# Router work of six tiles placed between the attention heads of the short tiles

**Profile.** One profiled execution on the slowest core, in us unless ns is written; L12 is line 12 of the kernel. 1 busy time (PEld: TensorE's weight loads), 2 busy tenths in 40 slices (PEclk: granted clock), 3 DMA queues, 4 the chain that ended last, 5 costly groups with the idle time before them and its releaser, 6 DMA issues.

```text
span 1097.7 us, 14769 instructions
## 1 busy us (share of the span) xinstructions
PE 993.2 (90%) x5380; PEld 671.5 (61%) x5380; DVE 416.1 (38%) x934; ACT 328.9 (30%) x803; POOL 145.7 (13%) x284
## 2 busy tenths in 40 slices
PE   5999999999988999999998963999999999999940
PEld 3565446455645655555554663888887888878830
DVE  2132053656654655455554245311111111111147
ACT  2233107455544644343332110111111111111115
POOL 2010003011053000000000001101001010010055
PEclk9999999999999999999999965899999999999985
DMA  9508000002005001011111363499999999999367
GB/s 346 128 1 315 11 0 1 1 20 68 1 19 204 9 1 39 1 40 39 39 39 39 134 260 120 154 340 351 341 346 346 327 352 327 345 358 340 147 215 284
DMA packets 59185, 176.95 MB, mean 161 GB/s; under 512 B 14720, under 2 KB 18176, under 8 KB 50944
## 3 DMA queue, kind: packets, MB, share of 16 engines
q1 hardware_dynamic: 51936, 159.54, 39.6%
q0 software_dynamic: 7200, 16.79, 4.6%
HBM read 151.14 MB, written 33.55 MB: 168 GB/s over the span
## 4 chain that ended last, share of the span: by engine, by line
PE 74%; issue 14%; DVE 4%; ACT 3%; DMA 3%; POOL 2%; SPq 0%; POOLq 0%; DVEq 0%; ACTq 0%
PE ps L975 21%; PE ps L599 12%; PE ps L986 10%; PE ps L602 8%; PE ps L573 6%; PE ps L883 5%; PE ps L827 2%; PE ps L790 2%; PE ps L914 1%; PE ps L853 1%; DMA mem<-in_w_in 1%; POOL mem L2032 1%; DMA expert_rows<-mem 1%; PE ps L694 1%; PE ps L683 1%
## 5 line engine op out<-in xcount | busy, mean ns | idle before, releaser
L975 PEld LDWEIGHTS ps<-mem 128*128 128x128 f32 x2048 | 236.5, 194 | 16.1 <-issue 16.1
L975 PE MATMUL ps<-mem 128*128 128x128 f32 x2048 | 236.8, 277 | 0.9 <-DVE mem L1845 0.9
L573 PE MATMUL ps<-ident,mem 128*128 128x128 f32 (+1 forms) x848 | 123.9, 280 | 19.4 <-DVE mem L1397 7.8
L573 PEld LDWEIGHTS ps<-ident,mem 128*128 128x128 f32 (+1 forms) x848 | 100.8, 142 | 64.1 <-issue 48.4
L599 PE MATMUL ps<-mem 128*128 128x512 f32 (+2 forms) x384 | 132.1, 503 | 4.8 <-ACT mem L1034 2.5
L883 PE MATMUL ps<-mem 128*128 128x512 f32 x256 | 119.4, 602 | 4.0 <-ACT mem L1280 3.6
L986 PE MATMUL ps<-mem 128*128 128x512 f32 x256 | 115.7, 595 | 0.0
L599 PEld LDWEIGHTS ps<-mem 128*128 128x128 f32 x384 | 72.9, 192 | 58.7 <-issue 51.4
L1257 ACT ACTIVATE mem<-ps,nmx 128x512 f32<-128x512 f32 (+3 forms) x96 | 55.0, 576 | 132.4 <-DVE nmx L1650 70.8
L1850 DVE TENSOR_TENSOR mem<-mem,ps 128x256 f32<-128x256 f32 x32 | 13.5, 421 | 201.6 <-PE ps L975 201.6
L602 PE MATMUL ps<-mem 128*128 128x512 f32 x192 | 83.4, 592 | 0.0
(11 more groups left out here) (322 smaller groups left out, 1023.5 us busy)
## 6 DMA issues: line engine op xcount, KB each, us to landing
mem<-in_w_gate SPq DMA_DIRECT2D x32, 1024.0 KB, 6.6
mem<-in_w_up SPq DMA_DIRECT2D x32, 1024.0 KB, 8.7
mem<-in_w_down SPq DMA_DIRECT2D x32, 1024.0 KB, 10.5
expert_rows<-mem SPq DMA_DIRECT2D x64, 256.0 KB, 3.2
mem<-in_x SPq DMA_DIRECT2D x16, 512.0 KB, 5.3
expert_rows<-mem SPq DMA_DIRECT2D x16, 512.0 KB, 5.5
mem<-in_w_in SPq DMA_DIRECT2D x2, 2048.0 KB, 13.5
mem<-in_w_out SPq DMA_DIRECT2D x1, 4096.0 KB, 13.4
```

The costliest lines, as they stand in the source:

```text
L573: return pe.transpose(out, in_, IDENT[0:n, 0:n])
L975: ins = pe.matmul(ps[2 + 2 * u + g][:, m * P:(m + 1) * P], WGU[w][:, g, k, m * P:(m + 1) * P], XGT[u][:, k, :], start=(k == 0), stop=(k == ...
```

**Starting point.**

| what | us |
|---|---|
| median of 3 runs | 1100.45 (1099.34 to 1101.19) |
| the profiled execution, its time | 1099.53 |
| its span | 1097.7 |
| TensorE busy | 993.2 (90%) |
| VectorE busy | 416.1 (38%) |
| ScalarE busy | 328.9 (30%) |

**Task.**

```python
    def block(args):
        qn, qr, idx = args
        s = (jnp.einsum('bqhd,bkhd->bhqk', qn, k_nope) +
             jnp.einsum('bqhr,bkr->bhqk', qr, k_rope)).astype(jnp.float32) * scale
        ...
        p = jax.nn.softmax(s, axis=-1).astype(v.dtype)
        return jnp.einsum('bhqk,bkhd->bqhd', p, v)
...
        x = x + jnp.concatenate([y_m, y_r, y_a], axis=-1) @ w_out[l]
        x = x + hier_moe(rmsnorm(x, norm2_g[l]), w_group[l], b_group[l], w_expert[l], b_expert[l],
                         w_gate[l], w_up[l], w_down[l])
...
def hier_moe(x, w_grp, b_grp, w_exp, b_exp, w_gate, w_up, w_down):
    t = x.reshape(T, D)
    grp_p = jax.nn.softmax((t @ w_grp + b_grp).astype(jnp.float32), axis=-1)
    g_val, g_idx = lax.top_k(grp_p, 1)
    exp_logits = (t @ w_exp + b_exp).astype(jnp.float32).reshape(T, N_GROUPS, EXPERTS_PER_GROUP)
    ...
```

**Modification.** The transposes of tile j move to the end of step `ROUTE_AT[j]`, its router products to the end of the step after: six tiles inside the steps 34 to 62, the seventh at 68, the eighth behind the loop as before. The first six use banks 1 and 3, which the short heads leave free, and bank 1 for the router's result; their transposed rows lie in columns of the keys' buffer that short heads don't read, in four buffers. TensorE's product over the squares moves from ahead of the transposes of the probabilities to the end of its step, for all tiles. VectorE takes the due pieces of a step in the reverse order of tiles.

```diff
--- before.py
+++ after.py
@@ -135,7 +135,9 @@
 
         XNOFF = (19456, 23552, 18432, 22528, 17408, 21504, 19456, 23552)
         X2N = [at(o, 1024) for o in XNOFF]
-        X2NT = [at(R3 + 1024 * j, 1024).rearrange("p (k n) -> p k n", k=KD) for j in range(2)]
+        ROUTED = 6
+        X2NT = [[at(1024 * (2 * (j % 4) + h) + 512 if j < ROUTED else R3 + 1024 * (j % 2) + 512 * h, 512).rearrange("p (k n) -> p k n", k=4)
+                 for h in range(2)] for j in range(NT)]
 
         WOFF = (0, 16384, R2, R3)
         WGU = [at(o, 4096).rearrange("p (g k n) -> p g k n", g=2, k=KD) for o in WOFF]
@@ -396,7 +398,14 @@
         DUE = {"squares": 2, "scale": 3, "half0": (4, 5, 6), "add0": 6, "half1": (7, 8, 9), "add1": 9, "sumsq2": 10, "norm2": 11}
 
         DUE_LAST = {"squares": 2, "scale": 3, "half0": (4,), "add0": 4, "half1": (5,), "add1": 5, "sumsq2": 6, "norm2": 7}
-        LAST = N + NT + 1
+        LAST = N + NT
+        ROUTE_AT = (34, 37, 40, 45, 53, 61, N + 4)
+
+        def turn_bank(j, h):
+            return 1 + 2 * h if j < ROUTED else 2 * (j % 2) + h
+
+        def router_bank(j):
+            return 1 if j < ROUTED else 4 + j % 2
 
         def out_bank(t, b):
             return 6 if t == NT - 1 and b == 1 else 7
@@ -887,8 +896,6 @@
 
             def between(n):
                 for t, off in due(n):
-                    if off == plan(t)["squares"]:
-                        squares(t)
                     for b in range(2):
                         if off in plan(t)[f"half{b}"]:
                             parts = ((0, 1, 2), (3, 4, 5), (6, 7)) if t < NT - 1 else (tuple(range(KD)),)
@@ -897,21 +904,21 @@
 
             def x2n_turn(j):
                 pe.wait_ge(x2n_ready, j + 1)
+                if 1 <= j <= ROUTED:
+                    pe.wait_ge(r_sb, j)
                 for h in range(2):
-                    if j >= 2:
-                        pe.wait_ge(x2nt_act if h == 0 else x2nt_dve, j - 1)
+                    if 1 <= j <= ROUTED:
+                        pe.wait_ge(x2nt_act if h == 0 else x2nt_dve, j)
                     for q in range(4):
                         k = 4 * h + q
-                        ins = turn(ps[2 * (j % 2) + h][:, q * P:(q + 1) * P], X2N[j][:, k * P:(k + 1) * P])
+                        ins = turn(ps[turn_bank(j, h)][:, q * P:(q + 1) * P], X2N[j][:, k * P:(k + 1) * P])
                     ins.then_inc(x2nt_ps, 1)
 
             def router(j):
                 pe.wait_ge(x2nt_act, j + 1)
                 pe.wait_ge(x2nt_dve, j + 1)
-                if j >= 2:
-                    pe.wait_ge(r_sb, j - 1)
                 for k in range(KD):
-                    ins = pe.matmul(ps[4 + j % 2][:, 0:36], X2NT[j % 2][:, k, :], WR[:, k * 36:(k + 1) * 36],
+                    ins = pe.matmul(ps[router_bank(j)][:, 0:36], X2NT[j][k // 4][:, k % 4, :], WR[:, k * 36:(k + 1) * 36],
                                     start=(k == 0), stop=(k == KD - 1))
                 ins.then_inc(r_ps, 1)
 
@@ -937,10 +944,13 @@
                     kbs = ATT[2 * m][0] + 1
                     values(m, (kbs + 1) // 2, kbs)
 
-                if N + 1 <= n <= N + NT - 1:
-                    x2n_turn(n - N - 1)
-                if N + 2 <= n <= N + NT:
-                    router(n - N - 2)
+                if n in ROUTE_AT:
+                    x2n_turn(ROUTE_AT.index(n))
+                if n - 1 in ROUTE_AT:
+                    router(ROUTE_AT.index(n - 1))
+                for t, off in due(n):
+                    if off == plan(t)["squares"]:
+                        squares(t)
             x2n_turn(NT - 1)
             router(NT - 1)
 
@@ -1286,9 +1296,9 @@
 
             def turn_evac(j):
                 act.wait_ge(x2nt_ps, 2 * j + 1)
-                if j >= 2:
-                    act.wait_ge(r_ps, j - 1)
-                act.activation(X2NT[j % 2][:, 0:4, :], ps[2 * (j % 2)][:, :].rearrange("p (k n) -> p k n", k=4), ACT.Copy).then_inc(x2nt_act, 1)
+                if 4 <= j < ROUTED:
+                    act.wait_ge(r_ps, j - 3)
+                act.activation(X2NT[j][0], ps[turn_bank(j, 0)][:, :].rearrange("p (k n) -> p k n", k=4), ACT.Copy).then_inc(x2nt_act, 1)
 
             def square_pair(m):
                 t, p = m // 4, m % 4
@@ -1310,8 +1320,8 @@
                 if n in EVAC_AT:
                     square_pair(EVAC_AT[n])
                 between(n)
-                if N + 1 <= n <= N + NT - 1:
-                    turn_evac(n - N - 1)
+                if n in ROUTE_AT:
+                    turn_evac(ROUTE_AT.index(n))
             turn_evac(NT - 1)
 
             act.wait_ge(rt_a, 1)
@@ -1683,7 +1693,7 @@
                 dve.tensor_tensor(X2[:, i, s], ps[out_bank(t, b)][:, :], XR[t % 2][:, s], ALU.add).then_inc(x2_half if b == 0 else x2_ready, 1)
 
             def between(n):
-                for t, off in due(n):
+                for t, off in reversed(due(n)):
                     if off == plan(t)["scale"]:
                         dve.wait_ge(ya_rstd, t + 1)
                         y = YAT[t % 2].rearrange("p (k n) -> p k n", k=4)
@@ -1709,14 +1719,14 @@
 
             def turn_evac(j):
                 dve.wait_ge(x2nt_ps, 2 * j + 2)
-                if j >= 2:
-                    dve.wait_ge(r_ps, j - 1)
-                dve.tensor_copy(X2NT[j % 2][:, 4:8, :], ps[2 * (j % 2) + 1][:, :].rearrange("p (k n) -> p k n", k=4)).then_inc(x2nt_dve, 1)
+                if 4 <= j < ROUTED:
+                    dve.wait_ge(r_ps, j - 3)
+                dve.tensor_copy(X2NT[j][1], ps[turn_bank(j, 1)][:, :].rearrange("p (k n) -> p k n", k=4)).then_inc(x2nt_dve, 1)
 
             def router_evac(j):
                 i = ORDER[j]
                 dve.wait_ge(r_ps, j + 1)
-                dve.tensor_tensor(LG[:, i * 36:(i + 1) * 36], ps[4 + j % 2][:, 0:36], BRT[:, :], ALU.add).then_inc(r_sb, 1)
+                dve.tensor_tensor(LG[:, i * 36:(i + 1) * 36], ps[router_bank(j)][:, 0:36], BRT[:, :], ALU.add).then_inc(r_sb, 1)
 
             row_max(0)
             qt_evac(NT - 1)
@@ -1730,10 +1740,10 @@
                 if n < N:
                     probs_evac(n)
                 between(n)
-                if N + 1 <= n <= N + NT - 1:
-                    turn_evac(n - N - 1)
-                if N + 2 <= n <= N + NT:
-                    router_evac(n - N - 2)
+                if n in ROUTE_AT:
+                    turn_evac(ROUTE_AT.index(n))
+                if n - 1 in ROUTE_AT:
+                    router_evac(ROUTE_AT.index(n - 1))
             turn_evac(NT - 1)
             router_evac(NT - 1)
             dve.wait_ge(r_sb, NT)
```

**Outcome.** New time over old: 1.0037, so close to no change.

The changed kernel took 1103.38 us (median of 20 runs, 1100.11 to 1107.03), the kernel before 1099.19 us (20 runs, 1096.94 to 1101.39): a ratio of 1.0037, 95% interval 1.0029 to 1.0046. It is 4.2 us slower, a small effect but one whose interval lies above 1. The forecast was 1098.0 with a range up to 1101.5.

The account below looks back on a forecast made before the run. TensorE was taken as the bound in attention and its tail, so only idle time counts: 8.7 - 4.6 (10.9 won against 15.5 moved in) - 2.5 + 0.8 = 2.4 us less. Likeliest 1098.0 us, range 1094.5 to 1101.5.

Parts of the forecast that it names:

- The tail loses 10.9 us and gets 2.5 us of half clock back: Tail: last transposes ready at 631.5 instead of 642.40 us, 10.9 us won; half clock after the gaps costs 2.5 us.
- 8.7 us were said to fill the time until the last projection starts: Tail before the change: 8.7 us of row transposes and router work fill the time until the last projection at 614.88.
- 8.7 us of the 13.0 us of waits in the heads go away: Heads: the later product over the squares covers most of GpSimd's lag, removing 8.7 of 13.0 us of TensorE's waits.
- The clock's 0.8 us: Heads: 0.8 us comes back from half clock at the gap at 587 us.
- 1.4 + 1.5 + 2.0 + 2.0 us for the four short tiles: Heads, short tiles: waits expected to go, which with 1.8 us for the first tile make the 8.7 us.
- The stated way to be slower: VectorE's and ScalarE's chain, carrying moved copies, gives back at most 4 us of waits: about 3 us more, 1103.5; slower 0.12.

**Why the prediction was wrong.**

**The outcome.** The change made the kernel 4.2 us slower (1103.38 against 1099.19 us) and was forecast to make it faster (1098.0 us, 2.4 less than the 1100.45 known then). The main cause is the move of six tiles' transposes and router products, 15.5 us of TensorE's work, out of the tail. There it had filled the time that the last tile's chain of scale, projection and second norm needs anyway, so taking it out gave only 7.2 us back; in the heads TensorE was busy, so putting it in cost 15.1 us. Both are from the trace of a kernel with the move alone, which took 1106.40 us, 7.5 more than before. In its tail TensorE waits 8.7 us where it had waited 1.5, and the projection's 16 products behind the longest wait took 9.88 us at half clock instead of 7.11. The change's reordering worked the other way: alone it took the kernel to 1094.51 us, 4.4 less. Sum of the two parts: 7.5 - 4.4 = 3.1; the whole change cost 4.2, and the difference of 1.1 is within what these medians can tell.

**"The tail loses 10.9 us and gets 2.5 us of half clock back": right.** The forecast was 8.4 us less, the trace shows 8.5. After the change the last tile's chain is bare: TensorE waited 0.88 us ahead of the product over the squares, 2.61 ahead of the last projection (together 3.5, forecast as 3.6), 2.92 ahead of the last transposes. The projection's 16 products took 9.86 us instead of 7.11 behind the wait of 2.61 us, and over their first 3.5 us the granted clock was 0.50, its lower level, 1.2 GHz. The page "TensorE: Matmul & The Clock Gate" of the Trainium skill says in its Part 1 that an idle TensorE is held at 1.2 GHz and that activity releases it to 2.4; the trace agrees, with 9.86 against 7.11 us for the same 16 products. One reading beside the sum was off: of the router work, 8.7 us were said to fill the time until the last projection starts, but ahead of it stand three tiles' transposes and two tiles' router products, 3 x 0.87 + 2 x 1.71 = 6.0 us.

**"8.7 us of the 13.0 us of waits in the heads go away": this step failed.** The heads were to take 15.5 us of moved work for 6.8 us more, and 6.0 with 0.8 of clock given back; their stage grew by 13.7 us. From the first scores to the last projection products of the short tiles, all of TensorE's waits (the 13.0 us and 2.1 for copies of ScalarE) went from 15.1 to 11.5 us in the changed kernel, 3.6 less and not 8.7. With the reordering alone, where nothing else moved, they went to 12.3 us, 2.8 less: 1.7 over the short tiles (8.5 to 6.8), 1.1 over the long ones (6.6 to 5.5). The clock's 0.8 us did not come back either: the six projection products behind the last head's wait took 4.39 us, where they had taken 4.47 (2.81 with the reordering alone), and a new stretch at half clock cost 1.5 us.

**What was read wrongly.** The prediction counted 1.4 + 1.5 + 2.0 + 2.0 us for the four short tiles, as if rstd would be ready that much earlier once TensorE no longer waited for the sum of squares. But ScalarE works through its list in order, and the next head's exponential stands ahead of the probabilities' copy and of rstd; it starts only when VectorE has the row maximum of scores that TensorE has just finished. The rows of the changed kernel show the chain: scores (L836), maximum (L1657), exponential (L1267), copy (L1280), 1.7 us of an older tile's sum of squares (L1293 and the three short pieces behind it), and only then the two functions that give rstd, the tile's scale factor (L1289, L1290), for which the projection (L892) waits, though their input from TensorE (L875) was there 1.9 us before the first of them started.

```profile
540.78 0.89 PE L836 MATMUL ps<-mem 96*128 96x384 f32 x2
...
542.05 0.56 DVE L1657 TENSOR_REDUCE nmx<-ps 128x1 f32<-128x384 f32 x1
542.64 0.58 ACT L1267 ACTIVATE mem<-ps,nmx 128x384 f32<-128x384 f32 x1 [3.08 <-DVE nmx L1657]
...
542.91 0.39 PE L875 MATMUL ps<-mem,ones 128*128 128x128 f32 x2
...
543.21 0.48 ACT L1280 ACTIVATE mem<-ps 128x384 f32<-128x384 f32 x1
...
543.58 1.05 ACT L1293 ACTIVATE junk<-mem 128x1024 bf16<-128x1024 f32 x1
...
545.20 0.35 ACT L1289 ACTIVATE mem<-ps,epsc 128x128 f32<-128x128 f32 x1
545.58 0.31 ACT L1290 ACTIVATE mem<-mem 128x128 f32<-128x128 f32 x1
...
546.03 2.81 PE L892 MATMUL ps<-mem 128*128 128x512 f32 x6 [1.11 <-ACT mem L1290]
```

The same page of the Trainium skill, in "Architectural detail: the array is 16× 32×32, not 1× 128×128", calls ScalarE's queue strictly first in, first out; the rows agree. That this order was the block is shown by reversing it in the changed kernel, so that rstd goes ahead of the older tile's sum of squares: the waits for rstd over the short tiles fell from 4.2 to 0.3 us and the kernel from 1103.38 to 1097.04 us.

**The moved work met almost none of the waits.** The waits of the short tiles stand in steps 35 and 36, 42 and 44, 50 and 52, 58 and 60; the pieces went into steps 34 and 35, 37 and 38, 40 and 41, 45 and 46, 53 and 54, 61 and 62. In the kernel with the move alone TensorE's waits over the short tiles were still 3.5 + 2.7 + 0.6 = 6.8 of 8.5 us, and its heads grew by 15.1 us. In the changed kernel the new stretch at half clock stood behind the first tile's router (granted clock 0.79 at 507 to 515 us): scores 1.92 us instead of 1.02, the projection's six products 3.42 instead of 2.81.

```profile
509.50 1.92 PE L836 MATMUL ps<-mem 96*128 96x512 f32 x2
511.21 3.42 PE L892 MATMUL ps<-mem 128*128 128x512 f32 x6
```

**Was it the move, or only ScalarE's order?** The move. With all reorderings and the router work left behind the heads the kernel took 1089.48 us, with the same orders and the move 1097.04: the move costs 7 to 8 us with the heads' waits for rstd mostly out of the way as well. With three tiles in the heads instead of six, and ScalarE's order as in the change, it took 1097.65. A move to the very steps at which TensorE waits was not run, so it stays open what another placement would bring.

**The stated way to be slower** was that no more than 4 us of the waits are given back, which would make 1103.5 us. It named the right term, with 3.6 us measured. That the kernel took 1103.38 is in part luck, as the 1103.5 was counted from 1100.45 (3 us more, where 4.2 were measured). Its reason, that the moved copies would load VectorE's and ScalarE's chain, is not what the runs show: the reordering alone, without any moved copy, gave back only 2.8 us of waits. It had been given a chance of 0.12.

What stays open: over the reordering alone, the whole change cost the heads 2.1 us more than the moved work is long (17.6 for 15.5 us). By the rows, the two stretches at half clock (1.5 us at 507 to 515, 1.6 us at 601) less 0.8 us of waits would make 2.3 of it, but no run took the clock away.

**What to carry to other kernels.**

Before moving work off a stretch, ask what it hides there: the time that a stretch gives back is its work less the waits that the chain beneath it then lays bare (15.5 us of work gave back 7.2 here), and the time that it costs elsewhere is its work less the waits at exactly the steps where it lands (15.1 of 15.5). The Trainium skill, "Perfetto Trace Analysis", Optimization Strategy, says that performance may be improved by interleaving regimes where the most-contended engine changes over time; here both stretches had TensorE busy, and the interleaving cost 7 to 8 us. Where an engine works through a list in order, look at what stands in it ahead of the piece that is waited for: taking rstd ahead of an older tile's work on ScalarE was one word and gave 5 to 6 us (1094.51 to 1089.48, and 1103.38 to 1097.04).

**What the runs showed of the hardware.**

The granted clock differs from run to run of one kernel, and the time with it. The changed kernel's fastest run, 1100.11 us, had a mean granted clock of 0.957, its slowest, 1107.03 us, one of 0.952. With the reordering alone five runs stand at 1091.91 to 1092.36 us with 0.961, five at 1096.07 to 1096.20 with 0.958 or 0.959, and the other two at 1094.5 with 0.960. So runs of one kernel differ by 4 us and more along with their granted clock, as much as the change itself brings; which of the two sets the other no run separates. With the same instructions ahead of it, the piece behind the first tile's router ran at half clock in the changed kernel (the scores 1.92 us) and at full clock in the kernel with three tiles in the heads (1.02 us). The Trainium skill's page "TensorE: Matmul & The Clock Gate" says in Part 1, of its own kernels, that the same kernel has a different number of slow products from run to run, and puts the penalty of the clock's ramp below 1% of a typical kernel's span. No run here isolates the ramp; the 4 us between the two groups of runs are 0.4% of the span, which is the size of the effect under study.
